# Small products moved between parts of dense tiles, the gates' tile as eight narrow products, attention values by feature, and two banks read sooner

## The diff under test

In block 1 the stick-breaking logits are issued in three parts and the forgetting scores in four (scores and decays of each query tile), each after one part of the contraction of a dense tile, and no longer in one group ahead of it. Their waits go along, and `tile_products` has a hook for it.

```diff
-            def tile_products(dst, slot, n, first=None, order=range(KT)):
-                for at, k in enumerate(order):
+            def tile_products(dst, slot, n, first=None, between=None):
+                for k in range(KT):
...
-                        pe.wait_ge(S("normed"), normed(first, at))
-                    mm = part_products(dst, slot, k, act_hi[:, k, 0:n], act_lo[:, k, 0:n], at == 0, at == KT - 1)
+                        pe.wait_ge(S("normed"), normed(first, k))
+                    mm = part_products(dst, slot, k, act_hi[:, k, 0:n], act_lo[:, k, 0:n], k == 0, k == KT - 1)
+                    if between is not None and k < KT - 1:
+                        between(k)
+                return mm
+            def narrow_products(dst):
+                for k in range(KT):
+                    i = k % 4
+                    mm = pe.matmul(dst[32 * i:32 * (i + 1)], branch_w[:, k, :], act_in[:, k, 0:SEQ], start=(k < 4),
+                                   stop=(k >= 4), skip_group_check=True)
...
-            def sb_logits(r):
-                projected(QS[r])
+            def sb_logits(r, part):
...
-                if r > 0:
-                    pe.wait_ge(S("sb_weights"), r)
-                    pe.wait_ge(S("fox_weights"), r)
-                pe.matmul(ps[0:META, 4, 0:SEQ], k[0][:, 0:META], q[0], start=True, **kw)\
-                    .then_inc(S("logit_parts"), 1)
-                pe.matmul(ps[:, 3, P:SEQ], k[1][:, META + P:CTX], q[1][:, P:SEQ], start=True, **kw)\
-                    .then_inc(S("logit_parts"), 1)
-                pe.matmul(ps[:, 2, 0:SEQ], k[0][:, META:META + P], q[0], start=True, **kw)\
-                    .then_inc(S("logit_parts"), 1)
-                pe.wait_ge(S("logit_parts"), 3 * r + 1)
-                pe.matmul(ps[0:META, 4, SEQ:2 * SEQ], k[1][:, 0:META], q[1], start=False, **kw)
-                pe.wait_ge(S("logit_parts"), 3 * r + 2)
-                pe.matmul(ps[:, 3, 0:P], k[0][:, META + P:CTX], q[0][:, P:SEQ], start=False, **kw)
-                pe.wait_ge(S("logit_parts"), 3 * r + 3)
-                pe.matmul(ps[:, 2, SEQ:2 * SEQ], k[1][:, META:META + P], q[1], start=False, **kw)\
-                    .then_inc(S("sb_logits"), 1)
+                if part == 0:
+                    projected(QS[r])
+                    if r > 0:
+                        pe.wait_ge(S("sb_weights"), r)
+                        pe.wait_ge(S("fox_weights"), r)
+                    pe.matmul(ps[0:META, 4, 0:SEQ], k[0][:, 0:META], q[0], start=True, **kw)\
+                        .then_inc(S("logit_parts"), 1)
+                    pe.matmul(ps[:, 3, P:SEQ], k[1][:, META + P:CTX], q[1][:, P:SEQ], start=True, **kw)\
+                        .then_inc(S("logit_parts"), 1)
+                if part == 1:
+                    pe.matmul(ps[:, 2, 0:SEQ], k[0][:, META:META + P], q[0], start=True, **kw)\
+                        .then_inc(S("logit_parts"), 1)
+                    pe.wait_ge(S("logit_parts"), 3 * r + 1)
+                    pe.matmul(ps[0:META, 4, SEQ:2 * SEQ], k[1][:, 0:META], q[1], start=False, **kw)
+                if part == 2:
+                    pe.wait_ge(S("logit_parts"), 3 * r + 2)
+                    pe.matmul(ps[:, 3, 0:P], k[0][:, META + P:CTX], q[0][:, P:SEQ], start=False, **kw)
+                    pe.wait_ge(S("logit_parts"), 3 * r + 3)
+                    pe.matmul(ps[:, 2, SEQ:2 * SEQ], k[1][:, META:META + P], q[1], start=False, **kw)\
+                        .then_inc(S("sb_logits"), 1)
...
-            def fox_scores(r):
-                projected(QF[r])
-                pe.wait_ge(S("masks_landed"), 16)
-                pe.wait_ge(S("decay_sums"), 1)
-                if r > 0:
-                    pe.wait_ge(S("fox_weights"), r)
-                q = [proj[half_of(j), QF[r], META:CTX] for j in range(2)]
-                k = [proj[half_of(j), KF[r], :] for j in range(2)]
-                for t, (c0, nk) in enumerate(((0, META + P), (META + P, CTX))):
+            def fox_scores(r, t, decays):
+                c0, nk = ((0, META + P), (META + P, CTX))[t]
+                if not decays:
+                    if t == 0:
+                        projected(QF[r])
+                        pe.wait_ge(S("masks_landed"), 16)
+                        pe.wait_ge(S("decay_sums"), 1)
+                        if r > 0:
+                            pe.wait_ge(S("fox_weights"), r)
+                    q = [proj[half_of(j), QF[r], META:CTX] for j in range(2)]
+                    k = [proj[half_of(j), KF[r], :] for j in range(2)]
...
+                else:
...
-                mm.then_inc(S("fox_scores"), 1)
+                    if t == 1:
+                        mm.then_inc(S("fox_scores"), 1)
...
-                if at == 3 and 0 <= r < 3:
-                    sb_logits(r)
...
-                if at == 5 and 0 <= r < 3:
-                    fox_scores(r)
+                def between(k):
+                    if at == 3 and 0 <= r < 3 and k in (0, 2, 4):
+                        sb_logits(r, k // 2)
+                    if at == 5 and 0 <= r < 3 and k in (0, 1, 3, 4):
+                        fox_scores(r, k // 3, k % 3)
...
-                tile_products(ps[:, t % 2, 0:CTX], (T_IN1 + t) % SLOTS, CTX,
-                              "norm1" if t == 0 else None).then_inc(S("proj1_ready"), 1)
+                tile_products(ps[:, t % 2, 0:CTX], (T_IN1 + t) % SLOTS, CTX, "norm1" if t == 0 else None, between)\
+                    .then_inc(S("proj1_ready"), 1)
```

```diff
+def bank2(t):
+    return 6 if t == 2 else t % 2
...
+        branch_w = f0_flat[:, 0:KT * 32].rearrange("p (k c) -> p k c", k=KT)
...
-                if t == 4:
+                if t == 5:
+                    pe.wait_ge(S("proj2_plain"), plain_upto(GL0))
...
-                if is_shifted(t - 2):
+                if t > 2 and is_shifted(t - 2):
...
+                elif t > 4:
+                    pe.wait_ge(S("proj2_plain"), plain_upto(t - 2))
+                def between(k):
+                    if t == GL0 + 1 and k == 3:
+                        pe.wait_ge(S("branch_copied"), 1)
+                        pe.matmul(ps[0:32, bank2(GL0), SEQ:2 * SEQ], C("fold32"), proj2[:, GL0, :], start=True,
+                                  stop=True, skip_group_check=True).then_inc(S("branch_folded"), 1)
+                if t == GL0:
+                    mm = narrow_products(ps[:, bank2(t), 0:SEQ])
...
-                    pe.wait_ge(S("proj2_plain"), plain_upto(t - 2))
-                tile_products(ps[:, t % 2, 0:SEQ], (T_IN2 + t) % SLOTS, SEQ).then_inc(S("proj2_ready"), 1)
+                    mm = tile_products(ps[:, bank2(t), 0:SEQ], (T_IN2 + t) % SLOTS, SEQ, None, between)
+                mm.then_inc(S("proj2_ready"), 1)
...
-            round_tiles(0, SEQ, act_in, (2, 3))
-            split_hi(T_IN2 + SLOTS - 2)
-            round_tiles(0, SEQ, act_in, range(4, KT))
-            split_hi(T_IN2 + SLOTS - 1)
+            round_tiles(0, SEQ, act_in, range(2, KT))
+            split_hi(T_IN2 + GL0 + 1)
...
-                    act.activation(shift_buf[:, k % 2, 1:1 + SEQ], ps[:, t % 2, 0:SEQ], ACT.Copy, scale=V("mu", k))\
+                    act.activation(shift_buf[:, k % 2, 1:1 + SEQ], ps[:, bank2(t), 0:SEQ], ACT.Copy, scale=V("mu", k))\
...
-                    act.activation(proj2[0:24, t, :], ps[0:24, t % 2, 0:SEQ], ACT.Sigmoid).then_inc(S("proj2_plain"), 1)
+                    act.activation(proj2[:, t, :], ps[:, bank2(t), 0:SEQ], ACT.Copy).then_inc(S("branch_copied"), 1)
...
-                    act.activation(proj2[:, t, :], ps[:, t % 2, 0:SEQ], ACT.Copy,
+                    if t == GL0 + 1:
+                        act.wait_ge(S("branch_folded"), 1)
+                        act.activation(proj2[0:24, GL0, :], ps[0:24, bank2(GL0), SEQ:2 * SEQ], ACT.Sigmoid)\
+                            .then_inc(S("proj2_plain"), 1)
+                    act.activation(proj2[:, t, :], ps[:, bank2(t), 0:SEQ], ACT.Copy,
...
-                if t == 3:
+                if t == 4:
...
-            split_lo(T_IN2 + SLOTS - 2)
+            b, half = place(T_IN2 + GL0)
+            dve.wait_ge(landed[b % RING], 16 * (b // RING + 1))
+            dve.tensor_copy(branch_w, ring[:, b % RING, half, :, 0:32]).then_inc(S("w_split"), 1)
```

```diff
-        nsa_acc = yT[:, 4:8, :].rearrange("p a b -> p (a b)").rearrange("p (t f) -> p t f", t=2)
+        nsa_acc = yT[:, 4:8, :]
...
-                pe.wait_ge(S("nsa_exps"), u + 1)
+                pe.wait_ge(S("nsa_scaled"), u + 1)
...
-                for t in range(2):
-                    for g in range(KVH):
-                        dst = ps[:, 7, (t * KVH + g) * HD:(t * KVH + g + 1) * HD]
-                        for kt in range(t + 1):
-                            w0 = (t + kt) * P
-                            mm = pe.matmul(dst, pt_nsa[:, g, w0:w0 + P], vt_nsa[:, br, kt, grp(g)],
-                                           start=(kt == 0), stop=(kt == t), skip_group_check=True)
+                for g in range(KVH):
```

(99 more changed lines are left out.)

## The program it belongs to

```python
# block 1
u, qf, kf, vf, fl, qs, ks_, vs = jnp.split(rmsnorm(h, norm1[i]) @ w_in[i], IN_SPLITS, axis=-1)
s = jnp.einsum('bhqd,bhkd->bhqk', qb, k32) * scale + cb[..., None] - c[:, :, None, :]   # forgetting attention
z = jnp.einsum('bhqd,bhkd->bhqk', qb, k32) * scale                                       # stick-breaking attention
...
# block 2: q has 8 heads of 64, keys and values 2 heads, gl has 24 columns
q, kc, vc, ks, vs, kw, vw, gl = _split(p, NSA_SIZES)
gates = jax.nn.sigmoid(gl).reshape(B, T, Hk, G, 3)
...
p_s = jax.nn.softmax(s, axis=-1)
o_s = jnp.einsum('bhgqm,bhqmd->bqhgd', p_s, vg)
...
p_w = jax.nn.softmax(jnp.where(ok_w, s, NEG), axis=-1)
o_w = jnp.einsum('bhgqk,bkhd->bqhgd', p_w, vwb)
return gb[..., 0:1] * o_c + gb[..., 1:2] * o_s + gb[..., 2:3] * o_w
```

## Baseline

| what | before |
|---|---|
| time, median of 3 runs | 740.44 us (740.04 to 741.17) |
| the profiled execution, its own time | 742.46 us |
| its span | 740.7 us, granted clock 0.994 |
| TensorE matmuls busy | 720.0 us (97%), 6404 instructions |
| VectorE busy | 514.6 us (69%) |
| ScalarE busy | 417.9 us (56%) |
| share of TensorE in the chain that ended last | 86% |

### Its profile

The page is one execution under the profiler, slowest core; times in us unless marked ns, Lnnn a source line. Parts: engine busy times, 40 slices in busy tenths (PEclk is TensorE's granted clock), DMA queues, the critical chain, the costliest instruction groups (busy, mean ns, idle before and its releaser), DMA issues.

```text
span 740.7 us, 16011 instructions
## 1 busy us (share of the span) xinstructions
PE 720.0 (97%) x6404; PEld 649.9 (88%) x6404; DVE 514.6 (69%) x930; ACT 417.9 (56%) x738; POOL 15.7 (2%) x23
## 2 busy tenths in 40 slices
PE   6999999999999999998999999999999999999996
PEld 5887778988888899997998998898988888889995
DVE  4575467777999984448466865574579989995445
ACT  5564664675666663338777653342576666665332
POOL 0000000200000000001000000000020000000000
PEclk9999999999999999999999999999999999999999
DMA  6542233446755555452433333311245545545531
GB/s 235 198 146 77 97 118 111 168 147 255 258 198 198 174 200 193 170 174 93 170 133 115 115 114 116 117 61 59 78 152 185 213 170 196 200 170 192 199 120 57
DMA packets 16738, 113.78 MB, mean 154 GB/s; under 512 B 2000, under 2 KB 2128, under 8 KB 3632
## 3 DMA queue, kind: packets, MB, share of 16 engines
q1 hardware_dynamic: 15984, 109.22, 41.3%
q0 software_dynamic: 704, 3.85, 1.5%
HBM read 112.01 MB, written 1.05 MB: 153 GB/s over the span
## 4 chain that ended last, share of the span: by engine, by line
PE 86%; DVE 6%; ACT 3%; DMA 3%; issue 2%; SPq 0%; DVEq 0%; ACTq 0%
PE ps L585 19%; PE ps L570 13%; PE ps L572 12%; PE ps L571 12%; PE ps L587 10%; PE ps L931 6%; DMA ring<-in_weights 2%; DVE w_lo L1889 2%; PE ps L1013 2%; PE ps L1067 1%; ACT w_hi L1408 1%; PE ps L757 1%; PE ps L998 1%; DMA vec<-in_vecs 1%; DVE acts L2089 1%
## 5 line engine op out<-in xcount | busy, mean ns | idle before, releaser
L1889 DVE TENSOR_TENSOR w_lo<-ring,w_hi 128x1024 fp32r<-128x1024 f32 x194 | 236.8, 1222 | 104.9 <-ACT w_hi L1408 103.2
L1408 ACT ACTIVATE w_hi<-ring 128x1024 fp32r<-128x1024 f32 x194 | 204.6, 1055 | 113.1 <-PE ps L572 100.3
L585 PE MATMUL ps<-acts,w_hi 128*128 128x512 f32 x704 | 246.6, 394 | 1.0 <-ACT act_in L1561 0.8
L587 PE MATMUL ps<-acts,w_lo 128*128 128x256 f32 x704 | 197.8, 281 | 0.0
L585 PEld LDWEIGHTS ps<-acts,w_hi 128*128 128x128 f32 x704 | 132.4, 188 | 31.6 <-DVE acts L2089 1.9
L570 PE MATMUL ps<-acts,w_hi 128*128 128x256 f32 (+1 forms) x464 | 138.5, 298 | 3.3 <-DVE arena L2264 1.4
L587 PEld LDWEIGHTS ps<-acts,w_lo 128*128 128x128 f32 x704 | 132.6, 188 | 0.1
L572 PE MATMUL ps<-acts,w_lo 128*128 128x256 f32 (+1 forms) x464 | 132.7, 286 | 0.0
L571 PE MATMUL ps<-acts,w_hi 128*128 128x256 f32 (+1 forms) x464 | 132.5, 285 | 0.0
L571 PE MATMUL ps<-hid_lo,w_hi 128*128 (+1 forms) x352 | 99.8, 284 | 0.0
L572 PE MATMUL ps<-hid_hi,w_lo 128*128 (+1 forms) x352 | 99.8, 284 | 0.0
(11 more groups left out here) (365 smaller groups left out, 906.1 us busy)
## 6 DMA issues: line engine op xcount, KB each, us to landing
ring<-in_weights SPq DMA_DIRECT2D x101, 1024.0 KB, 4.8
res<-in_xT SPq DMA_DIRECT2D x2, 544.0 KB, 4.2
ring<-in_weights SPq DMA_DIRECT2D x2, 512.0 KB, 4.6
cst<-in_consts POOLq DMA_DIRECT2D x1, 1024.0 KB, 5.3
out_features<-yT SPq DMA_DIRECT2D x4, 256.0 KB, 2.2
cst<-in_consts POOLq DMA_DIRECT2D x1, 945.5 KB, 5.0
vec<-in_vecs POOLq DMA_DIRECT2D x1, 677.0 KB, 4.2
cst<-in_consts POOLq DMA_DIRECT2D x1, 656.0 KB, 10.4
```

The costliest lines, as they stand in the source:

```text
L585: pe.matmul(ps[:, bank, :].rearrange("p (x t) -> p x t", x=2), w_hi[:, slot, k, :], acts[:, :, at, 0:SEQ], start=(k == 0), stop=(k == KT - ...
L587: return pe.matmul(ps[:, bank, 0:SEQ], w_lo[:, slot, k, :], act_hi[:, at, 0:SEQ], start=False, stop=(k == KT - 1), skip_group_check=True)
L1408: act.activation(w_hi[:, t % SLOTS].rearrange("p k c -> p (k c)"), ring[:, b % RING, half].rearrange("p k c -> p (k c)"), ACT.Copy)\
L1889: dve.tensor_tensor(w_lo[:, t % SLOTS].rearrange("p k c -> p (k c)"), ring[:, b % RING, half].rearrange("p k c -> p (k c)"), w_hi[:, t % S ...
```

## Timing with the edit

Faster: a run takes 0.62% less time than it did.

The kernel takes 737.52 us (median of 7 runs, 736.81 to 738.07) where the kernel before took 740.44 us (7 runs beside it). The ratio is 0.9938, with a 95% interval of 0.9916 to 0.9959: faster by 0.4 to 0.8%. The two medians alone give 0.9961, 2.9 us, just outside that interval; so the size of the gain is known to a microsecond or two only. Chips differ by up to 2.4 us in the kernel before, so only ratios, and traces stretch by stretch, are compared across sets.

What follows compares the result with a forecast made beforehand. The prediction took TensorE to bound the kernel wherever the change acts and what follows: 3.6 + 1.4 + 1.0 + 0.4 - 1.2 = 5.2 us saved, giving 735.3 us, range 732.5 to 738.6 us.

Steps and rivals of the forecast that it cites:

- Values of the attention branches by feature: Block 2's eight units: a wide and a narrow pair of products replace twelve passes of 1.48 us, saving 3.6 us.
- VectorE's scaling should be done before the weights are turned: In block 2's units: the scaling would be finished in time, as the old scaling was; no cost set in the sum.
- Gates' tile and early bank: Start of block 2's projection: eight narrow products and a fold replace 24, saving 1.4 us; less idle ahead saves 1.0 us.
- The transposes: The eight transposes, 1.02 us between a product and the wait for its kept result, go: 0.4 us saved.
- The interleaving: Block 1's small products between dense ones: fifteen more interruptions, less the switches inside old groups, lose about 1.2 us.

## Afterwards

### Why the prediction was right, and where it was not

The kernel after is faster by 0.6%, with an interval of 0.4 to 0.8% (737.52 us against 740.44), because TensorE, which bounds it, has less to do in two places, and later work passes both gains on. The main cause is the values of block 2's two attention branches, made in four products a unit and not in six: 3.0 us. The forecast was 735.3 us (740.44 less 5.2 is 735.2), between 732.5 and 738.6; the direction and the range held, the likeliest time was 2.2 us too low.

That the time lay in the range is in part luck. The sum had four terms: values, gates' tile with its bank, transposes, and interleaving. With the sizes that the traces show, they give 3.0 + 1.9 + 0.4 - 4.2 = 1.1 us saved, so 739.3 us, above the range. (The 4.2 us is an estimate: it takes block 1's first round of heads to lose 1.39 us, as the other two do.) What made up the rest stood in no term: 0.5 us in the part of block 1 that follows the rounds of heads, and TensorE's clock.

- **Values of the attention branches by feature, forecast 3.6 us saved.** It was sized a little high, though below the 0.5 us a unit that its own terms give (1.48 less 0.58 and 0.4). With this part put back (and the eight transposes, which belong to the old layout) the kernel was as slow as before (741.63 us where before took 742.88 on the same chip, ratio 0.9998, interval 0.9980 to 1.0017), and the eight units took 76.89 us in place of 73.86: 3.03 us. One unit's products fell from 1.36 us to 0.80 us. They are four products on two column halves, in place of six that moved 64 columns each past weights of 128 columns. Eight times that would have been 4.5 us.
- **The step "VectorE's scaling should be done before the weights are turned" failed**, and that is most of what is missing. In two of eight units the turning of the weights waited for the scaling, 0.7 us of idle time. With the slow start behind each wait it came to 1.1 us: 0.53 and 0.70 us from the last dense product to the turning, where 0.12 us is usual, and 0.07 us more in each turning. The scaling stood behind a weight split in the first case, and in the second behind 4.5 us of VectorE's work in a row, on the keys of the recurrence, a shifted tile and a weight split. With the scaling on the result, no turning waited. The remaining 0.3 to 0.4 us is in the last two units, whose old products took 1.28 us in the chain and not the 1.48 us that the sum took for all eight.
- **Gates' tile and early bank, forecast 2.4 us, measured 1.94 us.** With the old tile and banks alone put back, the kernel took 741.43 us, 0.9979 of before, and the stretch from the norm ahead of block 2 to the first unit of scores took 31.49 us and not 29.56. The tile in eight narrow products took 1.07 us, a little more than the 0.93 us forecast, where 24 dense ones take 2.8 us, and the fold with the way out of the dense products and back took 0.74 us where 0.5 us was set. The wait of 1.42 us for the first shifted tile went; 0.72 us of it came back as a wait for ScalarE's tanh.
- **The transposes, forecast 0.4 us.** In the timeline around them, a step of 1.58 us (510.40 to 511.98 us) became one of 1.17 us (505.62 to 506.79 us), of which 0.53 us is a wait for VectorE, so the size held there. In the whole stretch it can't be seen, as that moves by 3 us from one execution to another.
- **The interleaving, forecast 1.2 us lost: a mis-sized term.** Rounds two and three of block 1's heads became 2.79 us longer, 1.39 us a round. A round has five more interruptions, so each costs 0.28 us on the average and not the 0.08 us that was set (0.1 us for the return to dense products, less the switches inside a group). Leaving the dense products costs 0.1 us as well. And the logits lost a pair of products that ran side by side in the group: the products themselves took 2.74 us in their three parts and 2.33 us in the group. With the logits alone back in a group, the two rounds took 66.68 us where the kernel before takes 65.49 and the kernel after 68.28: so the three cuts in the forgetting scores cost 0.20 us each, and the two in the logits 0.40 us each.
- **What the sum did not hold at all is the clock.** With the logits and the forgetting scores put back into whole groups, the granted clock fell, to a mean of 0.84, 0.81 and 0.79 in the 8 to 11 us around and behind each of three groups of forgetting scores, which is 1.5 to 1.8 us each time (0.19 x 8 us in the second), and the time did not clearly improve (737.83 us, ratio to before 0.9927, interval 0.9904 to 0.9949, where the kernel after has 0.9938 and 0.9953 in two sets). In six profiles with the forgetting scores between dense parts, eighteen rounds, it never fell there. The kernel before shows one such stretch of three in its profile (0.83 from 35 to 41 us, 0.86 from 41 to 46 us). So the interleaving is paid back, more or less, through something else than was counted. The granted clock of whole executions agrees: its mean is 0.9945 and 0.9955 in 25 and 11 runs of the kernel before on two chips, 0.9980 and 0.9972 in 7 and 6 runs of the kernel after, and 0.9922 in 6 runs with whole groups. As an estimate, if TensorE sets the time throughout, the kernel after wins 1.3 to 2.6 us over the kernel before by its clock, and some 4 us over the kernel with whole groups, as much as the interleaving costs. The clock of that stretch was there to read ahead; the sum took no clock into account, and the mean of 0.994 hides it.

The Trainium skill says in "TensorE: Matmul & The Clock Gate", section "Part 1: The HAM clock gate", that the array's clock is gated by how busy it has recently been and is low unless activity releases it. The trace of the kernel with whole groups agrees in that the clock fell behind a group of small products and rose again within dense ones: in the second round these are 0.23 us apart from 71.57 us on, and 0.13 us again from 75.11 us on. Its records show TensorE busy all the while.

The Trainium skill states on the same page, "TensorE: Matmul & The Clock Gate", section "Part 3: Packing small matmuls — row/col tiling", that products of few output columns can run side by side in column groups of their own. The trace agrees: the sixteen passes of the gates' tile in four column quarters took 1.07 us, 0.07 us for each, while in the products of decay and rate, passes of the same 256 columns that pair on two row halves, a pair came every 0.21 us.

Two things stay open: whether the interleaving as a whole gains or loses a microsecond, as the intervals with and without it overlap; and why the clock falls behind some groups and not behind others of the same products, as it fell behind one of three in the kernel before and behind three of three in the kernel with whole groups (the clock of a whole run does not tell where in it the clock fell). Interleaving only the forgetting scores held the clock and took rounds two and three from 68.28 to 66.68 us, but its median lead of 1.0 us over the kernel after lies within the spread.

### What to carry to other kernels

Where TensorE is the bound, give the operand with few columns the stationary place, and put independent results into different column parts: here 0.56 us of 1.36 us a unit. Where a scaling is moved from the result to an operand, look at when that operand's consumer comes: slack that the old order had may be gone in a few units only. And read the granted clock stretch by stretch behind each run of small products before pricing their order; a mean of 0.994 hid stretches that cost 1.5 us or more each.

### What was not expected of the hardware

TensorE's clock fell to its lower level although its records show no idle time: with the logits and forgetting scores of block 1 in whole groups, TensorE was busy for 11.00 of 11.00, 8.00 of 8.00 and 8.00 of 8.00 us in the three stretches where the granted clock was 0.84, 0.81 and 0.79. What stood ahead each time was 2.9 us of products with 64 and 6 rows of weights. The group of stick-breaking logits, 2.3 us of 64-row products, lowered it in none of nine rounds (three each in the kernel before, the one with whole groups, and the one with the logits alone in a group).
